# RMSNorm statistics of an encoder layer: squares summed on GpSimd in fp32 before the matmul with ones

## The edit

In the blocks of `sums_at` ACT writes each square in fp32 into one of four buffers SQF (the first keeps the running sum) and GpSimd adds it; the last add writes the sum in bf16 to SQS. `n_stats` then needs one matmul with ones. `sums_at` is every block of the two MID phases and blocks 0 to 2 of the last phase; the other blocks, and the norm at the kernel's start, keep eight matmuls. The statistics of a summed block are issued one group later (mo = 1), or, where the next block is block 4, behind mo = 4 (nk = 11) or mo = 6 (nk = 8). After the first MID phase the V projection of block 0 goes ahead of `n_stats(3)`, what follows it stays behind it, and the modulations start two units later.

```diff
+        SQF = [SCR[:, i * 1024:(i + 1) * 1024].bitcast(F32) for i in range(4)]
+        B_sqf = [Buf() for _ in range(4)]
+        SQS = [TW[3 + i][:, 256:512].bitcast(BF16) for i in range(2)]
+        B_sqs = [Buf() for _ in range(2)]
+        summed = set()
+
+        def n_sum(tb, k):
+
+            n = TBS[tb][1]
+            if k == 0:
+                act(SQF[0][:, 0:n], xt(0, tb), AF.Square, [XB[0][tb]], [B_sqf[0]])
+                return
+            i = 1 + (k - 1) % 3
+            act(SQF[i][:, 0:n], xt(k, tb), AF.Square, [XB[k][tb]], [B_sqf[i]])
+            o, b_ = (SQF[0], B_sqf[0]) if k < 7 else (SQS[tb % 2], B_sqs[tb % 2])
+            P.op("gpsimd", lambda e: e.tensor_tensor(out=o[:, 0:n], in0=SQF[0][:, 0:n], in1=SQF[i][:, 0:n],
+                                                     op=ALU.add), reads=[B_sqf[0], B_sqf[i]], writes=[b_])
+            if k == 7:
+                summed.add(tb)
+
         def n_stats(tb):
             n = TBS[tb][1]
             bank = nbank[tb] = stat_bank()
-            mm([(PB[bank][:, 0:n], ones_bf[:], SQB[k][:, 0:n], k == 0, k == 7) for k in range(8)],
-               B_sq + [B_const], [PBB[bank]])
+            if tb in summed:
+                summed.discard(tb)
+                mm([(PB[bank][:, 0:n], ones_bf[:], SQS[tb % 2][:, 0:n], True, True)],
+                   [B_sqs[tb % 2], B_const], [PBB[bank]])
+            else:
+                mm([(PB[bank][:, 0:n], ones_bf[:], SQB[k][:, 0:n], k == 0, k == 7) for k in range(8)],
+                   B_sq + [B_const], [PBB[bank]])
@@ out_phase
             prev = None
+            sums_at = (0, 1, 2, 3, 4) if order is MID else (0, 1, 2)
+            def stat_mo(prev, tb):
+                if prev not in sums_at:
+                    return 0
+                return 1 if tb < 4 else (4 if nk > 8 else 6)
+            if norm is not None:
+                alias_seed(B_sqf, B_sq)
+                alias_seed(B_sqs, B_tw[3:5])
             for tb in order:
+                if norm is not None and tb not in sums_at:
+                    alias_seed(B_sq, B_sqf)
                 for mo in range(8):
                     bank = out_mm(tb, mo, wt, nk, rhs, rb(tb))
-                    if norm is not None and prev is not None and mo == 0:
+                    if norm is not None and prev is not None and mo == stat_mo(prev, tb):
                         n_stats(prev)
                         modq.extend([lambda k=k, t=prev: norm(t, k) for k in range(8)])
                     out_evict(tb, mo, bank, gate_ap, gate_buf)
                     if norm is not None:
-                        n_sq(tb, mo)
+                        (n_sum if tb in sums_at else n_sq)(tb, mo)
@@ after the first MID phase
         cnt["stat"] = 0
+        run_mods(wrap(v_units(0, 0)), 0)
         n_stats(3)
         modq.extend([lambda k=k: n_mod(3, k, 1, 3) for k in range(8)])
-        alias_seed([B_vst, B_vc, B_vcone], B_sq)
+        alias_seed(B_tw[3:5], B_sqs)
+        alias_seed([B_vst, B_vc, B_vcone], B_sqf)
         pool_set(lambda e: e.memset(vc_ext[:, :, :, :, 64:66].bitcast(F32), bfpair(2.0)), [B_vcone])
         cache_loads(0)
-        run_mods(wrap(v_units(0, 0)), 2)
```

## What the kernel has to compute

```python
def rmsnorm(x, g):
    y = xf * lax.rsqrt(jnp.mean(xf * xf, axis=-1, keepdims=True) + EPS)
    return y * g

h = modulate(rmsnorm(x, g_ffn1), sh1, sc1)
x = x + 0.5 * gt1 * swiglu(h, w_ffn1_in, w_ffn1_out)
h = modulate(rmsnorm(x, g_mix), sh2, sc2)
z = h @ w_in        # q, k, v, forget gates, conv and merge gates
...                 # forgetting attention and a short convolution, merged into m
x = x + gt2 * (m @ w_out)
h = modulate(rmsnorm(x, g_ffn2), sh3, sc3)
x = x + 0.5 * gt3 * swiglu(h, w_ffn2_in, w_ffn2_out)
y = rmsnorm(x, g_final)
```

## Where the time went without the edit

| | us |
|---|---|
| median of three runs | 1898.44 (1896.52 to 1899.95) |
| the profiled execution | 1898.12 |
| its span on the slowest core (3) | 1896.6 |
| the other cores' spans | 1893.5 to 1895.6 |
| PE busy | 1805.8 (95% of the span) |
| DVE busy, ACT busy, POOL busy | 764.0, 768.2, 136.1 |

### Profiler output for the unedited kernel

One profiled execution on the slowest core, in us unless ns is written; L12 is line 12 of the kernel. 1 busy time (PEld: TensorE's weight loads), 2 busy tenths in 40 slices (PEclk: granted clock), 3 DMA queues, 4 the chain that ended last, 5 costly groups with the idle time before them and its releaser, 6 DMA issues.

```text
span 1896.6 us, 35591 instructions; the slowest of 8 cores (1893.5 to 1896.6 us)
## 1 busy us (share of the span) xinstructions
PE 1805.8 (95%) x13360; PEld 962.7 (51%) x13360; DVE 764.0 (40%) x1405; ACT 768.2 (41%) x1492; POOL 136.1 (7%) x223
## 2 busy tenths in 40 slices
PE   3799999999998799999999999999999999999997
PEld 1245545554444465656565656665444444544443
DVE  1343233212466355545555555554642223322255
ACT  2463100111465566666565666665751110011132
POOL 2002000110005200000000000000000000000000
PEclk9899999999999899999999999999999999999999
DMA  9703603895127231323133322333232210422013
GB/s 177 195 4 60 104 1 58 142 159 82 56 101 156 58 82 36 83 35 83 35 84 52 88 51 66 68 115 79 79 60 42 34 29 1 78 34 41 10 67 123
DMA packets 42319, 137.92 MB, mean 73 GB/s; under 512 B 5497, under 2 KB 7913, under 8 KB 39049
## 3 DMA queue, kind: packets, MB, share of 16 engines
q0 software_dynamic: 25392, 81.03, 26.2%
q1 hardware_dynamic: 16760, 54.62, 8.1%
HBM read 180.18 MB, written 36.22 MB: 114 GB/s over the span
## 4 chain that ended last, share of the span: by engine, by line
PE 89%; DMA 4%; DVE 3%; issue 2%; ACT 1%; POOL 1%; DVEq 0%; ACTq 0%; POOLq 0%; SPq 0%
PE pb L463 85%; PE pb L461 4%; DMA RG<-w_ada 2%; DVE tw L639 1%; DMA RX<-xT 1%; DMA fd<-RX 1%; DVE RX L690 1%; PE pb L1269 0%; DVE RX L651 0%; ACT RG L473 0%; ACT tw L473 0%; POOL RX L551 0%; DMA RX<-fd 0%; DVE RG L676 0%; POOL RX L548 0%
## 5 line engine op out<-in xcount | busy, mean ns | idle before, releaser
L463 PE MATMUL pb<-H,wsall 128*128 128x512 bf16 (+1 forms) x5760 | 1151.7, 348 | 22.9 <-ACT H L473 9.6
L463 PEld LDWEIGHTS pb<-H,wsall 128*128 128x128 bf16 x5760 | 509.6, 98 | 517.7 <-issue 41.1
L473 ACT ACTIVATE tw<-pb 128x512 bf16<-128x512 f32 (+3 forms) x320 | 169.3, 533 | 652.3 <-PE pb L463 643.0
L473 ACT ACTIVATE RG<-pb 128x512 bf16<-128x512 f32 (+3 forms) x688 | 345.1, 532 | 179.9 <-PE pb L463 152.8
L463 PE MATMUL pb<-RG,wsall 128*128 128x512 bf16 (+1 forms) x2080 | 387.6, 348 | 2.2 <-DVE RX L690 1.8
L676 DVE TENSOR_TENSOR RG<-pb,tw 128x512 bf16<-128x512 f32 (+1 forms) x218 | 132.8, 611 | 477.1 <-PE pb L463 434.6
L463 PEld LDWEIGHTS pb<-RG,wsall 128*128 128x128 bf16 x2080 | 186.7, 98 | 200.7 <-issue 5.3
L463 PE MATMUL pb<-RX 68*128 68x512 bf16 (+3 forms) x640 | 215.3, 349 | 10.0 <-DMA RX<-fd 10.0
L461 PEld LDWEIGHTS pb<-RX,RG 128*128 128x128 bf16 x2176 | 139.2, 97 | 107.6 <-issue 6.7
L690 DVE SCALAR_TENSOR_TENSOR RX<-pb,DER,RX 128x512 f32<-128x512 f32 (+1 forms) x192 | 112.5, 595 | 187.6 <-PE pb L463 182.0
L461 PE MATMUL pb<-RX,RG 128*128 128x65 bf16 x2176 | 169.7, 193 | 2.6 <-ACT RG L473 2.2
(11 more groups left out here) (108 smaller groups left out, 707.4 us busy)
## 6 DMA issues: line engine op xcount, KB each, us to landing
wsall<-w_in POOLq DMA_DIRECT2D x32, 512.0 KB, 6.8
wsall<-w_ada POOLq DMA_DIRECT2D x28, 512.0 KB, 12.4
wsall<-w1i POOLq DMA_DIRECT2D x22, 512.0 KB, 18.2
wsall<-w2i POOLq DMA_DIRECT2D x22, 512.0 KB, 9.8
RX<-xT SPq DMA_DIRECT2D x4, 2048.0 KB
xs<-RX SPq DMA_DIRECT2D x4, 2048.0 KB
kT<-RX SPq DMA_DIRECT2D x32, 256.0 KB
vo<-RX SPq DMA_DIRECT2D x32, 256.0 KB
```

The costliest lines, as they stand in the source:

```text
L463: ins = e.matmul(o, lhsT=l, rhs=r, start=st, stop=sp)
L473: return P.op("scalar", lambda e: e.activation(out=out, in_=in_, func=func, **kw), reads=reads, writes=writes)
```

## Timing with the edit

The edit saved 0.72% of the run time.

The median after the change is **1885.76 us**, against 1898.44 us before: faster, with a ratio of 0.9928 (95% interval 0.9915 to 0.9940). The forecast was 1881.2 us with a range of 1875 to 1890: the right sign and inside the range, but 4.6 us too fast.

What follows compares the result with a forecast made beforehand. TensorE (PE) was taken to bound the kernel, with M2's end a chain of DVE and ACT. M1 7.5, M2 5.2 and the last phase 4.5 sum to 17.2 us, from 1898.44 to 1881.2 us; range 1875 to 1890.

Steps and rivals of the forecast that it cites:

- M1: Second half of the first FFN's output, 11 matmuls a group: forecast to get 7.5 us shorter.
- Block 3's statistics: At M1's end, behind the first V group: their 1.51 us saving was counted at nothing.
- POOL's queue: Rival at M1's end: POOL's queue of loads rules there, 5 us in place of 7.5, total 1884; chance 0.12.
- The last phase: Blocks 0, 1 and 2 of the kernel's last phase: 1.51 us saved each, 4.5 us in all.
- a slow addition of 1.89 us: Rival: GpSimd adds take 1.89 us with DVE untouched, M2 loses 1, M1 gains 6.6, total 1888; chance 0.08.
- M2: The projection behind attention, 8 matmuls a group: forecast to get 5.2 us shorter.
- wrong "if waits at the statistics exceed 1.5 us a block": Sign against the forecast at the norm statistics; one wait of 1 to 2 us was expected, at M2's block 1.
- three adds at 1.30 end at 19.1: M2, block 1: the last add ends 1.8 us or so after the statistics are due at 17.5, net -0.3.
- the term of 2.0 us for a group on DVE: M2: an eviction and two modulations take DVE 3 x 0.67 = 2.0 us a group, against PE's 1.73.
- The other half of the term: M2, from block 4's start to the end of block 3's Exp: 28.8 us for 32.8, a gain of 4.0.
- The 1.2 us from blocks 0 and 1: M2's first two blocks: 1.51 us gained at block 0 and 0.3 lost at block 1, 1.2 together.
- PE itself would gain 1.5 more: M2's end: 1.5 us more for PE, left uncounted because the next FFN already waits 0.33 us for a Silu.

Runs made afterwards that it cites:

- experiment 9: Against the changed kernel, the first V projection at M1's end stands behind block 3's statistics again: four executions between 1885.7 and 1888.5 us, ratio interval 0.9952 to 1.0035.
- experiment 2: Against the changed kernel, sums on GpSimd in M1 alone, with M2 and the last phase back to eight squares and eight ones matmuls: 1891.0 us (0.9966).
- experiment 1: Against the changed kernel, M2 alone goes back to eight bf16 squares and eight matmuls with ones: 1886.3 us (0.9931).
- experiment 7: Against the changed kernel, in M2 seven squares on GpSimd and one on TensorE, block 2's statistics at block 4's fourth group: 1885.4 us (0.9929).
- experiment 6: Against the changed kernel, in M2 six squares on GpSimd and two on TensorE, block 2's statistics at block 4's fourth group: 1882.2 us (0.9911).
- Experiment 8: Against the changed kernel, block 3's statistics are issued ahead of the first Silu in the FFN behind M2, not behind it: 1883.0 us (0.9916).
- Experiment 4: Against the changed kernel, fourteen matmuls with unused results stand ahead of block 1's statistics in M2 to keep TensorE busy: 1885.95 us (0.9930).
- experiment 3: Against the changed kernel, M2's statistics are issued at the next block's fourth group in place of the second: 1885.4 us (0.9942).
- experiment 5: Against the changed kernel, block 3 in M2 keeps eight bf16 squares and eight matmuls with ones: 1885.4 us (0.9928).
- experiment 10: Fifteen unused GpSimd additions of several shapes put into the changed kernel's first FFN: 1.266 us each on 128 partitions at 512 columns; no kernel time given.

## Review

### Why the prediction was right, and where it was not

**M1, 7.5 forecast, 7.24 measured.** The reasons held one by one: 1.51 us a block where PE sets the pace, no wait at the statistics, block 4 in 7.8 us for 12.0. The missing 0.3 is block 4's. Block 3's statistics were counted at nothing, and experiment 9 cannot say more. The shift came through the row loads whole, as experiment 2 shows. The windows view from behind the first K group to attention now reads, beside the earlier trace rows:

```profile
566.71:619.63 52.92, 35.77 (x266) 19.88 (x263) 29.60 (x42) 28.25 (x52) 35.01 (x43) 0.85 0.71 156
```

PE busy for 35.8 us and DMA at 71%, as before, with a 9.2 us wait for the rows at its end: it is the same stretch, started earlier. POOL's queue did not rule it.

**The last phase, 4.5 forecast, 4.2 measured here and 4.5 in experiment 2 against 1.** The pattern of the earlier trace rows three times over.

**The total.** It stayed in the range because the range reached up to 1890 us for other reasons, POOL's queue and a slow addition of 1.89 us, and neither came true. That M2's shortfall fits under them is luck. By the prediction's own sign (wrong "if waits at the statistics exceed 1.5 us a block") its part on M2 was wrong: the wait was 3.24.

**M2, 5.2 forecast, 0.8 to 1.1 measured: the step that failed.** It is "three adds at 1.30 end at 19.1; the statistics are due at 17.5: a wait of about 1.8, net -0.3", with the term of 2.0 us for a group on DVE under it. The statistics were due 17.65 us into block 1, as forecast; the last addition ended at 20.75 in place of 19.1. Four things were mis-sized there:
- A chained addition is 1.27 + 0.20 = 1.47 us, not 1.30. The nearest row, 1.146 us, had the same columns but was another operation on another mix of types. Three additions make 0.5 us of the 1.65.
- A group with two modulations lasts 2.24 us on DVE, not 3 x 0.67 = 2.0, and eviction 5 ended 15.6 us into the block and not at 14.5. Four such groups make 1.0 of these 1.1 us. The rows below show it in block 2, where the evictions (L715) are 2.24 apart: the second modulation (L664) starts 0.91 us behind the first, the others 0.67. Both read the statistics from one PSUM bank, and the program counts whoever reads a bank as its writer (`excl=True` at L313, used at L120), so the second has to wait for the first to end. The row's releaser, ACT's square, is only the event that came last; it is not ScalarE that holds DVE up, since ACT had done with that TW buffer at 1348.01, half a microsecond before DVE was free for it, and itself waits for DVE. The trace before the change has the same spacing (the last three rows, in its block 1), and I had multiplied one instruction's spacing by three in place of reading the group's. No run without this wait was made.

```profile
1346.44 1.57 ACT L473 ACTIVATE H<-tw,MOD 128x512 bf16<-128x512 f32 x2 [0.39 <-DVE tw L664]
...
1347.11 0.74 DVE L715 SCALAR_TENSOR_TENSOR RX<-pb,MOD,RX 128x512 f32<-128x512 f32 x1
1347.77 0.74 DVE L664 SCALAR_TENSOR_TENSOR tw<-RX,DER,pb 128x512 f32<-128x512 f32 x1
1348.68 0.75 DVE L664 SCALAR_TENSOR_TENSOR tw<-RX,DER,pb 128x512 f32<-128x512 f32 x1 [0.17 <-ACT scr L473]
1349.35 0.75 DVE L715 SCALAR_TENSOR_TENSOR RX<-pb,MOD,RX 128x512 f32<-128x512 f32 x1
```

```profile
1338.58 0.74 DVE L639 SCALAR_TENSOR_TENSOR tw<-RX,DER,pb 128x512 f32<-128x512 f32 x1
1339.49 0.75 DVE L639 SCALAR_TENSOR_TENSOR tw<-RX,DER,pb 128x512 f32<-128x512 f32 x1 [0.17 <-ACT scr L473]
1340.15 0.74 DVE L690 SCALAR_TENSOR_TENSOR RX<-pb,MOD,RX 128x512 f32<-128x512 f32 x1
```

- The wait came out at 3.24, and it stops ACT as well as PE: the first square of the next block overwrites the accumulator. That dependence was in the diff, and the forecast had it for block 3 of the last phase but not for M2. What ACT's standstill costs by itself was not tried.
- The same lateness came again at block 2. There it was priced at nothing; the table has +1.8 us at block 1's Exp and another 2.0 at block 2's.

The other half of the term was right in kind. From block 4's first matmul to the end of block 3's Exp the forecast had 28.8 us for 32.8 before. Six wide and 28 narrow matmuls in a row from 1354.69 put block 4's start at 1354.69 + 6 x 0.216 = 1355.98, the Exp ends at 1385.97: 30.0, so 2.8 of the 4.0 came. The 1.2 us from blocks 0 and 1 became a loss of about 1.7.

With fewer chained additions the term comes back in steps (experiments 7 and 6), up to 5.2 us: the mechanism was the right one, the length of the chain was not.

**What the forecast had right about PE:** "PE itself would gain 1.5 more, but its sixth group in the next FFN waits 0.33 us already for a Silu behind that Exp". That is the step by which M2's 2.6 us on PE became 0.8. Experiment 8 shows the same edge from the other side.

**The clock was not the reason,** though it looked like it. On three cores the granted clock falls to 0.50, the lower of its two levels (1.2 GHz), for some 3 us behind the 3.24 us in which PE did nothing. Experiment 4 takes the fall away and leaves every Exp where it was, and of the changed kernel's cores that begin M2 alike, the three without the fall (0, 1 and 3) are no earlier than the three with it. That holds for a fall of this length: in experiments 3 and 5 single cores with one of 7 and of 5 us are 1.4 and 1.1 us later. A cost is one only if what it delays is waited for.

**No loss on DVE.** Its evictions last 748 ns beside an addition and 750 without one. The Trainium skill, "SBUF — State Buffer", section "Who interferes with whom", says that VectorE with at most one SBUF input does not contend with GpSimd; this trace agrees, 748 ns over the 592 evictions that overlap an addition.

**The addition's price.** Between 256 and 512 columns an addition grows by (1266 - 724) / 256 = 2.1 ns a column, with 0.18 us that does not depend on them. The Trainium skill, "GPSIMD Engine Reference", section "Elementwise — side-by-side cycle accounting", gives 4497 ns for 2048 fp32 columns, 2.2 ns each; an estimate from that page alone, a quarter of it, would be 1.12 us, below the 1.27 that the trace shows, since the part that does not shrink is missing in it.

### What to carry to other kernels

Where work moves to a slower engine in a chain, count what stands between the last producer and the consumer, not the engine's busy time: 13% busy on GpSimd, and yet its last two links in each block cost M2 four microseconds; leave the last links where they were and hand over only the early part of the sum. Find the event behind which the next phase really starts (here an Exp 5.2 us ahead of the matmul that waits) and forecast that one, since a phase that an engine leaves early may only move its wait. A cycle time includes the waits that the program puts between instructions of the same engine, and is read from the spacing of rows of before, not summed from the instructions.

### What was not expected of the hardware

- An fp32 addition on GpSimd costs the same on 16, 64 and 128 partitions (1.258, 1.255, 1.266 us at 512 columns); 0.14 us lie between two, each of which waits for the one before (experiment 10), and 0.20 where it waits for a square as well (M2).
- M2 begins at a granted clock of 0.57 to 0.63 on some cores and at 1.00 on others, in every kernel, and this shifts the whole of M2 by 1.5 to 2 us. PE had waited 1.3 us for a vector operation just ahead of it on both kinds; what makes the difference was not settled.
- A granted clock of 0.50 for some 3 us changed no time behind it (experiment 4); one of 5 to 7 us cost a core 1.1 to 1.4 us (experiments 5 and 3). The same wait of 3.24 us is followed by a fall on three cores of the changed kernel and by none on five; what decides it was not settled.
